# Weight grains of a decoder block loaded in pairs: one DMA of 128 rows of 16 KB in place of two of 8 KB

**Profiler page.** One profiled execution on the slowest core, in us unless ns is written; L12 is line 12 of the kernel. 1 busy time (PEld: TensorE's weight loads), 2 busy tenths in 40 slices (PEclk: granted clock), 3 DMA queues, 4 the chain that ended last, 5 costly groups with the idle time before them and its releaser, 6 DMA issues.

```text
span 258.1 us, 3543 instructions; the slowest of 8 cores (254.1 to 258.1 us)
## 1 busy us (share of the span) xinstructions
PE 230.8 (89%) x1592; PEld 167.9 (65%) x1592; DVE 36.1 (14%) x97; ACT 20.4 (8%) x41; POOL 5.8 (2%) x15
## 2 busy tenths in 40 slices
PE   0699999999999999999999999799999777777891
PEld 0699999999999998999984975233332224211220
DVE  1101111110011112211120251201110101100002
ACT  3000000000000000000012120101110100000001
POOL 1010000000010000000000200000000000000000
PEclk9999999999999999999999999988888888888887
DMA  4999999999999999999999999999999999999921
GB/s 82 347 319 314 343 345 343 336 334 333 329 313 345 325 343 345 349 336 325 319 334 342 345 343 347 349 345 333 340 358 338 344 317 321 343 340 340 295 92 41
DMA packets 13139, 81.51 MB, mean 316 GB/s; under 512 B 1602, under 2 KB 2114, under 8 KB 3652
## 3 DMA queue, kind: packets, MB, share of 16 engines
q1 hardware_dynamic: 13124, 81.29, 93.7%
HBM read 81.02 MB, written 0.26 MB: 315 GB/s over the span
## 4 chain that ended last, share of the span: by engine, by line
PE 63%; issue 31%; DMA 3%; DVE 1%; SPq 0%; POOLq 0%; POOL 0%; ACT 0%; ACTq 0%
PE ps L289 32%; PE ps L302 16%; PE ps L312 7%; PE ps L388 3%; DMA w_raw<-in_stream 3%; PE ps L371 3%; PE ps L267 1%; PE ps L432 0%; PE ps L362 0%; PE ps L401 0%; DVE x_own L656 0%; DVE xm L513 0%; PE ps L436 0%; PE ps L409 0%; POOLq L67 0%
## 5 line engine op out<-in xcount | busy, mean ns | idle before, releaser
L289 PE MATMUL ps<-xm,w_raw 128*128 128x128 f32 x704 | 81.8, 280 | 8.9 <-DMA w_raw<-in_stream 8.9
L289 PEld LDWEIGHTS ps<-xm,w_raw 128*128 128x128 f32 x704 | 81.4, 197 | 8.9 <-issue 8.9
L312 PE MATMUL ps<-w_raw,xm 128*64 128x512 f32 (+1 forms) x224 | 51.1, 610 | 5.3 <-DMA w_raw<-in_stream 4.5
L302 PE MATMUL ps<-hidden,w_raw 128*128 128x128 f32 x352 | 41.1, 277 | 0.0
L302 PEld LDWEIGHTS ps<-hidden,w_raw 128*128 128x128 f32 x352 | 39.9, 192 | 0.8 <-issue 0.8
L312 PEld LDWEIGHTS ps<-w_raw,xm 128*64 128x64 f32 x224 | 16.9, 150 | 34.0 <-issue 22.2
L345 PE MATMUL ps<-w_raw,hidden 128*64 128x512 f32 x88 | 25.4, 707 | 6.5 <-DMA w_raw<-in_stream 6.1
L345 PEld LDWEIGHTS ps<-w_raw,hidden 128*64 128x64 f32 x88 | 7.0, 153 | 23.0 <-issue 22.4
L513 DVE TENSOR_TENSOR gated<-ps,r_wide 128x256 f32<-128x256 f32 x11 | 4.7, 425 | 57.8 <-PE ps L289 57.7
L478 ACT ACTIVATE gated<-gated 128x256 f32<-128x256 f32 x11 | 4.6, 417 | 78.4 <-DVE gated L513 78.4
L513 DVE TENSOR_TENSOR h_own<-ps,gated 64x512 f32<-64x512 f32 (+1 forms) x6 | 3.9, 648 | 40.1 <-ACT gated L501 40.1
(11 more groups left out here) (67 smaller groups left out, 60.4 us busy)
## 6 DMA issues: line engine op xcount, KB each, us to landing
w_raw<-in_stream SPq DMA_DIRECT2D x74, 1024.0 KB, 33.5
w_raw<-in_stream SPq DMA_DIRECT2D x8, 256.0 KB, 16.9
x_win<-in_x SPq DMA_DIRECT2D x2, 256.0 KB, 5.3
w_pool<-in_pool SPq DMA_DIRECT2D x1, 256.0 KB, 28.7
w_spatial<-in_spatial SPq DMA_DIRECT2D x1, 256.0 KB, 26.6
out_own<-x_gained SPq DMA_DIRECT2D x2, 128.0 KB, 1.9
counts<-in_count SPq DMA_DIRECT2D x1, 128.0 KB, 30.1
bias_bc<-in_bias SPq DMA_DIRECT2D x2, 64.0 KB, 24.2
```

Source lines behind the costliest of these rows:

```text
L289: last = nc.tensor.matmul(ps[:, GU_BANK[g % 2], cut], block_of(n, KD * side + k), xm[:, k, :], start=k == 0, stop=k == KD - 1)
L302: last = nc.tensor.matmul(ps[:, DOWN_BANK[j % 2], 0:P], block_of(n, i % BLOCKS), hidden[:, b, :], start=b == 0, stop=b == FB - 1)
L312: made = nc.tensor.matmul(ps[rows, bank, 0:width], stat, span(n, lo + e * apart, width), start=first, stop=last)
```

**Starting point.**

- time, median of 3 runs: 259.92 us (259.53 to 272.45)
- the profiled execution: 259.85 us, span 258.1 us
- span of the 8 cores: 254.1 to 258.1 us
- PE busy: 230.8 us (89%)
- PE waits for w_raw in L289 (gate and up, first): 8.9 us, 1 time, at the start
- PE waits for w_raw in L312 (pair) and L345 (last down product): 4.5 us in 5 waits and 6.1 us in 8
- DMA moved: 81.51 MB, mean 316 GB/s; the queue of the loads holds 16 engines busy for 93.7%
- whole loads of w_raw: 74 of 1024 KB, median 33.5 us from issue to landing
- pieces of w_raw: 8 of 256 KB, median 16.9 us

**Task.**

```python
def swiglu(h, w_gate, w_up, w_down):
    return (jax.nn.silu(h @ w_gate) * (h @ w_up)) @ w_down

x = x + 0.5 * swiglu(rmsnorm(x, ffn1_norm), ffn1_w_gate, ffn1_w_up, ffn1_w_down)   # 1024 -> 2816 -> 1024
p = rmsnorm(x, mix_norm) @ w_in                                                    # 1024 -> 1536: u, v, z
y_a = gmlp_mixer(u, v, v_gain, w_s, b_s)    # gelu(u) * (causal W_s rmsnorm(gelu(v)) + b), 8 heads, chunks of 128
y_b = pool_mixer(z, w_pool, scale)          # causal means over windows 2/4/8/16, minus z, then a product
x = x + concat(y_a, y_b) @ w_out
x = x + 0.5 * swiglu(rmsnorm(x, ffn2_norm), ffn2_w_gate, ffn2_w_up, ffn2_w_down)
return rmsnorm(x, final_norm)
```

**Modification.** Two successive grains lie side by side in DRAM as well, so that each of the 128 rows of a pair is 16 KB long, and one DMA loads the pair into two neighbouring buffers. The ring has 18 buffers. A pair has one semaphore, so TensorE starts its first grain when both have landed, and the load of a pair waits until both grains of its predecessor in the ring are used. Grain 0 is still loaded in pieces and grain 1 alone; grain 74 is loaded alone and 75 in pieces. Issued are 36 loads of 2 MB, 2 of 1 MB and 8 of 256 KB.

```diff
--- before.py
+++ after.py
@@ -27,7 +27,7 @@
 BANK = 512
 GRAIN = 2048
 BLOCKS = GRAIN // P
-RING = 19
+RING = 18
 PIECES = 4
 CHUNKS = FB // 2
 HALO = 16
@@ -140,7 +140,7 @@
         spatial_loaded = sem("spatial_loaded")
         bias_loaded = [sem(f"bias_loaded{e}") for e in range(2)]
         gain_loaded = sem("gain_loaded")
-        w_loaded = [sem(f"w_loaded{s}") for s in range(RING)]
+        w_loaded = [sem(f"w_loaded{s}") for s in range(RING // 2)]
         piece_loaded = {(n, i): sem(f"piece_loaded{n}_{i}") for n in PIECED for i in range(PIECES)}
         half_set = sem("half_set")
         ones_set = sem("ones_set")
@@ -216,21 +216,29 @@
 
         @block.sync
         def _(sp):
-            def load(n, pieces=range(PIECES)):
+            def load_pieces(n, pieces=range(PIECES)):
+                for i in pieces:
+                    sp.dma_start(w_raw[:, n % RING, piece(i)], stream[n // 2, :, n % 2, piece(i)]).then_inc(
+                        piece_loaded[n, i], 16)
+
+            def load(n):
+
                 if n >= RING:
-                    sp.wait_ge(w_used, n - RING + 1)
-                if n not in PIECED:
-                    sp.dma_start(w_raw[:, n % RING, :], stream[n]).then_inc(w_loaded[n % RING], 16)
+                    sp.wait_ge(w_used, n - RING + 2)
+                if n + 1 not in PIECED:
+                    sp.dma_start(w_raw[:, n % RING:n % RING + 2, :], stream[n // 2]).then_inc(
+                        w_loaded[n % RING // 2], 16)
                     return
-                for i in pieces:
-                    sp.dma_start(w_raw[:, n % RING, piece(i)], stream[n, :, piece(i)]).then_inc(piece_loaded[n, i], 16)
+                sp.dma_start(w_raw[:, n % RING, :], stream[n // 2, :, 0, :]).then_inc(w_loaded[n % RING // 2], 16)
+                load_pieces(n + 1)
 
             sp.dma_start(x_win[:, 0:half, :], x_t[:, 0:half, :]).then_inc(x_loaded[0], 16)
             sp.dma_start(cols[:, :], columns).then_inc(cols_loaded, 16)
-            load(0, range(1))
+            load_pieces(0, range(1))
             sp.dma_start(x_win[:, half:, :], x_t[:, half:, :]).then_inc(x_loaded[1], 16)
-            load(0, range(1, PIECES))
-            for n in range(1, MIXER_LOADS):
+            load_pieces(0, range(1, PIECES))
+            sp.dma_start(w_raw[:, 1, :], stream[0, :, 1, :]).then_inc(w_loaded[0], 16)
+            for n in range(2, MIXER_LOADS, 2):
                 load(n)
             sp.dma_start(counts[:, :, :], pool_count).then_inc(counts_loaded, 16)
             sp.dma_start(w_pool[:, :], pool_w).then_inc(pool_loaded, 16)
@@ -240,7 +248,7 @@
                              spatial_bias[e:e + 1, :, :].to_broadcast([HEAD_DIM, PAIRS, OWN])).then_inc(
                     bias_loaded[e], 16)
             sp.dma_start(gain_row[:, :], final_gain).then_inc(gain_loaded, 16)
-            for n in range(MIXER_LOADS, N_GRAINS):
+            for n in range(MIXER_LOADS, N_GRAINS, 2):
                 load(n)
             for h in range(2):
                 sp.wait_ge(out_ready[h], 1)
@@ -259,8 +267,7 @@
                     if i % 4 == 0:
                         pe.wait_ge(piece_loaded[n, i // 4], 16)
                 elif i == 0:
-                    pe.wait_ge(w_loaded[n % RING],
-                               16 * sum(m % RING == n % RING and m not in PIECED for m in range(n + 1)))
+                    pe.wait_ge(w_loaded[n % RING // 2], 16 * (n // RING + 1))
 
             def norm_sum(norm, k):
                 pe.wait_ge(squared, KD * norm + k + 1)
@@ -750,6 +757,8 @@
             stream[n] = by_rows(w_out[what[1] * 2 * P:(what[1] + 1) * 2 * P])
         else:
             stream[n] = cut(mixer[what[0]], what[1])
+
+    stream = np.ascontiguousarray(stream.reshape(N_GRAINS // 2, 2, P, GRAIN).transpose(0, 2, 1, 3))
     columns = np.ascontiguousarray(np.concatenate([a[k].reshape(-1, P) for k in (
         "ffn1_norm", "ffn2_norm", "mix_norm", "gmlp_v_norm", "pool_scale")]).T)
     pool_w = by_rows(a["pool_w"][0].reshape(GROUPS * P, P))
```

**Outcome.** The edit cost 0.55% of the run time.

The changed kernel is a little slower: 1.0055 times the kernel before, with a 95% interval of 1.0028 to 1.0081, that is 1.4 us of 259.3. Run once more beside two experiments on one chip it gave 1.0068 (1.0042 to 1.0094), 1.8 us. The forecast was 2.5 us. The mean span of the eight cores over the executions so counted was 257.6 us in the first set and 257.4 in the second, where the kernel before, beside the experiments, had 256.3. The profiled execution took 260.82 us, with spans of 256.7 to 259.1 us (before: 254.1 to 258.1).

What follows compares the result with a forecast made beforehand. TensorE bounds the kernel until about 165 us, then the weight stream. Down product: 244.6 + 2.33 + 0.7 + 2.33 + 4.43 = 254.4 us, was 251.9; hence 259.9 + 2.5 = 262.4 us, range 257.5 to 266.0.

Steps and rivals of the forecast that it cites:

- That the stream bounds the end and its speed doesn't change: Weight stream after about 165 us: sets the end at 313 to 358 GB/s; no gain from 16 KB rows.
- That the start costs nothing: Grains 2 and 3: land near 19.1 us, asked for at 20.8; a miss would vanish in 10.6 us of later waits.
- That one buffer less starves nothing: Ring of buffers: the lead is at most 10 grains of 18, so nothing is starved.
- That grain 72 starts when 73 lands, and that this moves the end: Last whole pair: grain 72 waits for 73, to about 244.6 us; the down product ends 2.5 us later.
- The work behind that landing: Last four grains, without a gap: 2.33 + 0.7 + 2.33 + 4.43 us after 244.6, ending at 254.4 us.
- the 0.7 us of gap for the transposition and VectorE's copy: Between the last four grains: the transposition and its copy add 0.7 us to the sum.
- The clock: Pauses could lower the clock, or larger transfers land less evenly: some 266 us; slower by over 2% had 0.15.

Runs made afterwards that it cites:

- two experiments: Extra products filling the pause ahead of grain 72: six in the kernel before with the wait for 73 added, 1.0095; four in the changed kernel, 1.0124.

**Why the prediction had the direction and the cause right, and the size wrong.**

The main cause of the measured outcome, 1.0055 times the time before (1.0028 to 1.0081), is the wait for a whole pair at the end of the weight stream: TensorE may start grain 72 only when grain 73 has landed, and then has four grains left to compute after that landing in place of three. With the last pair alone loaded as two single grains, and everything else of the change kept, the kernel took 1.0017 times the time before (0.9989 to 1.0045). The mean span of the eight cores came back with it from 257.6 us to 256.1, where it was 256.3 before the change. With only that wait added to the kernel before it took 1.0133 times (1.0097 to 1.0168).

- **That the stream bounds the end and its speed doesn't change: right.** The argument was that slices in which half of the bytes travel in rows of 2 KB are as fast as those with 8 KB. From 2 to 240 us the stream ran at 334.8 GB/s with rows of 16 KB and 333.8 with 8 KB, on the mean of cores, which is 0.3%.
- **That the start costs nothing: right, though its reasoning missed.** Dividing 4.74 MB by the rate gave a landing of the second pair at 19.1 us, before TensorE asks for it at 20.8. It landed at 21.9 us on the slowest core of the changed kernel, and TensorE waited 2.25 us. By 20 us that core had moved 5.12 MB, more than all bytes up to that pair, so some of them belonged to later transfers. Bytes over rate say when that many bytes have moved, not when a given transfer is complete. The delay was absorbed as foreseen: the kernel with the last pair split kept waits of 0.4 to 2.6 us at this place on all cores and matched the time before.
- **That one buffer less starves nothing: right.** The kernel with the last pair split also had the ring of 18.
- **That grain 72 starts when 73 lands, and that this moves the end: right.** It was put at 244.6 us; it was 243.2 us on the mean of cores and 243.9 on the slowest. That this alone sets the size is where it went wrong, as the next two points say.
- **The work behind that landing: the term that was mis-sized, and the step that failed.** The sum had 2.33 + 0.7 + 2.33 + 4.43 = 9.8 us for the last four grains, hence a cost of 2.5 us. A core at the full clock needs 7.50 us, and the mean of the eight cores was 8.5. Two terms were too long. First, 2.33 us for a grain was read on core 0 of the profile before, whose granted clock was 0.81 from 200 us on; on core 1 it was 0.81 as well, and the other six cores took 1.94 us for a single grain and 3.65 for two. One core's durations were used for all. Second, the 0.7 us of gap for the transposition and VectorE's copy: the trace named that copy as the releaser of grain 73, but the code waits for it only at grain 75. After the change grain 73 follows 0.2 us behind the end of grain 72 (245.56 against 243.43 + 1.94). At the full clock the change then costs 7.50 us less the 6.1 to 6.4 us that such a core took before from the start of 73 to the end: 1.1 to 1.4 us.
- **The clock: missed as a term.** It stood in the prediction only as a way to a worse time, and the sum had nothing for it. Waits in pairs made the pause ahead of grain 72 2.0 to 2.7 us long. In five of eight cores the granted clock then fell to 1.2 GHz around grain 72, which took 2.8 to 3.6 us in place of 1.94, and the stretch to the end was 9.1 us. Filling the pause with idle products, in the kernel before with the one wait, brought seven of eight cores back from 8.8 to 10.3 us to 7.5, and the mean span of the eight cores from 259.0 to 257.7 us, with 256.3 before. In the changed kernel itself the same filling made the time worse, 1.0124 against 1.0068, so the share of the clock in its cost is read from its trace alone. The Trainium skill, page "TensorE: Matmul & The Clock Gate", section "HAM oscillation — how this bites in real kernels", describes such a pattern: products shorter than the DMA wait between them, after which the next burst starts at the low clock. The trace of the kernel with the one wait agrees, with 1.94 us of products, a pause of 3.98 us and then 3.68 us for grain 72 on core 5. In the changed kernel the clock fell also where the products were longer than the wait: on core 6 after 3.65 us of products and a pause of 2.43 us.

So the durations and the gap that were too long and the clock that was left out partly cancel, which is luck: 7.5 us on some cores and 9.1 on others, mean 8.5, instead of 9.8 everywhere. In the profiled executions the stretch from the start of grain 73 (before) or from its landing (after) to the end grew from 6.4 to 8.5 us on the mean of cores, and that point came 0.4 us earlier. Against 250.10 us before, the down product ended at 251.75 on the mean of cores, 1.65 us later, and 1.0 us later on the slowest (252.98 against 251.95). The measured 1.4 us lies between the two.

What stays open: with loads of 1 MB but the waits of the change the kernel took 1.0134 times (1.0092 to 1.0176) the time before, more than the change itself with 1.0068 (1.0042 to 1.0094) in its second run. Two intervals that just overlap don't prove a difference, but the mean spans, 258.1 and 257.4 us, point the same way. The stream was 0.4% slower in that run's profile (333.2 against 334.8 GB/s); whether that is the whole reason wasn't tested.

**What to carry to other kernels.**

Where a consumer follows a stream, the last transfers decide: what the consumer still has to do after the final landings is the tail, and grouping loads makes it longer by the work that could have been done between two landings. Nothing was gained here by grouping anywhere: with pairs up to the last but one the time was that of single loads (1.0017). If loads are grouped for another reason, group in the middle, where there is a lead, and keep the last few single. Before a duration goes into a sum, look at the granted clock of the core that it is read on and at the other cores; and where the trace names a releaser, check that the code waits for it there.

**What the runs showed of the hardware.**

- Pauses of TensorE of 2.0 to 2.7 us between bursts of 3.65 us were enough, on some cores and not on others, for the clock to fall from 2.4 to 1.2 GHz, and the longest of them, 2.69 us on core 3, was among those without a fall. At pauses of 3.7 to 4.2 us after bursts of 1.94 us all eight cores fell. The next grain then cost up to 1.7 us more (3.58 and 3.68 against 1.94). The kernel before shows it too: of the cores at the full clock, core 2 had a pause of 2.02 us and core 6 one of 1.98 in the last down product, and the two grains behind that of core 6 took 5.35 us in place of 3.65.
- In the profile before, cores 0 and 1 had a granted clock of 0.81 from 200 us on and took 2.33 us for a grain, while cores 2 and 3 of the same die had 0.96 and 1.00 from 200 to 240 us and took 1.94 us. The Trainium skill, page "TensorE: Matmul & The Clock Gate", section "Part 1: The HAM clock gate (the "warmup" mystery)", tells of a current limiter that grants 13/16 of the clock, 0.81, to a whole die. The figure agrees with the trace; that it holds for the whole die doesn't, and here the measurement decides.
- Rows of 16 KB in transfers of 2 MB moved the stream by 0.3% against rows of 8 KB in transfers of 1 MB (334.8 against 333.8 GB/s).
